# A two-layer trunk with mixture-of-experts: loading the seventh expert's gate and up weights after the first gather

### What does this kernel compute?

```
for l in range(DEPTH):                       # 2
    ...                                      # four mixers
    x = x + mixed @ w_out[l]
    x = x + hier_moe(rms_norm(x, norm_ffn[l]), ...)

def hier_moe(h, ...):                        # 4 groups x 8 experts, 512 tokens
    p_group = softmax(t @ w_group + b_group); g_sel = argmax(p_group)
    logits_e = (t @ w_expert + b_expert)[group g_sel]
    top_p, top_i = top_k(softmax(logits_e), 2)
    ...
    for g in range(N_GROUPS):
        a = einsum('td,edf->tef', t, w_gate[g])      # 1024 x 256 per expert
        u = einsum('td,edf->tef', t, w_up[g])
        act = silu(a) * u * gate[:, g, :, None]
        out = out + einsum('tef,efd->td', act, w_down[g])
```

### Which lines change?

SyncE waits, in each layer, for the arrival of the first gather (expert 0's rows) before it issues the gate and up weights of the seventh expert. These follow the second half of expert 3's weights in the queue as before, and the issues of `load_experts` follow them.

```diff
             def load_second(l):
 
+                sp.wait_ge(moe[l]["gather0"], 16)
                 gate_up(l, 6, 0, fixed(6), None)
 
             def load_experts(l):
```

### What did one profiled run look like?

The page is one execution under the profiler, slowest core; times in us unless marked ns, Lnnn a source line. Parts: engine busy times, 40 slices in busy tenths (PEclk is TensorE's granted clock), DMA queues, the critical chain, the costliest instruction groups (busy, mean ns, idle before and its releaser), DMA issues.

```text
span 1417.4 us, 19655 instructions
## 1 busy us (share of the span) xinstructions
PE 1307.6 (92%) x7572; PEld 799.2 (56%) x7572; DVE 593.8 (42%) x1444; ACT 414.0 (29%) x864; POOL 146.8 (10%) x158
## 2 busy tenths in 40 slices
PE   5999999899998999978699999998999999998883
PEld 5455857677455555545264567586764655555441
DVE  2365438777245222111253653387771542221113
ACT  4331233577032111111145122335750411111110
POOL 0000000000001232222100000000000023332221
PEclk9999999999999999999899999999999999999997
DMA  7111232000867999999852113210029589999996
GB/s 238 60 60 31 90 120 90 1 1 15 347 266 266 405 414 392 417 391 417 320 157 77 31 31 133 77 60 1 1 68 418 207 323 404 417 387 414 386 401 260
DMA packets 101180, 304.59 MB, mean 215 GB/s; under 512 B 24352, under 2 KB 55328, under 8 KB 75872
## 3 DMA queue, kind: packets, MB, share of 16 engines
q1 hardware_dynamic: 89888, 286.51, 52.5%
q0 software_dynamic: 11200, 16.83, 3.3%
HBM read 294.87 MB, written 28.33 MB: 228 GB/s over the span
## 4 chain that ended last, share of the span: by engine, by line
PE 78%; DMA 11%; DVE 4%; SPq 4%; issue 2%; ACT 1%; POOLq 0%; DVEq 0%; POOL 0%; ACTq 0%
PE bank L700 18%; PE bank L996 12%; PE bank L703 9%; PE bank L1105 8%; PE bank L978 6%; DMA area<-moe_w_up 5%; DMA X<-moe_w_up 4%; PE bank L758 4%; PE bank L776 3%; PE bank L966 2%; PE bank L767 2%; SPq L540 2%; SPq L548 2%; PE bank L836 2%; PE bank L886 2%
## 5 line engine op out<-in xcount | busy, mean ns | idle before, releaser
L700 PE MATMUL bank<-area 128*128 128x256 f32 (+3 forms) x896 | 260.3, 448 | 0.0
L996 PE MATMUL bank<-area 128*64 128x256 f32 x1856 | 223.1, 395 | 25.0 <-DMA area<-moe_w_up 23.0
L700 PEld LDWEIGHTS bank<-area 128*128 128x128 f32 x896 | 168.7, 191 | 78.2 <-issue 58.2
L1521 DVE TENSOR_TENSOR area<-bank,C 128x512 f32<-128x512 f32 x78 | 53.9, 692 | 339.8 <-PE bank L966 317.7
L996 PEld LDWEIGHTS bank<-area 128*64 128x64 f32 x1856 | 141.6, 142 | 88.4 <-issue 28.1
L978 PE MATMUL bank<-area 128*64 128x512 f32 x544 | 131.7, 605 | 1.5 <-DVE area L2116 1.5
L703 PE MATMUL bank<-area 128*128 128x512 f32 x288 | 126.4, 595 | 0.0
L1105 PE MATMUL bank<-area 128*128 128x512 f32 x256 | 113.7, 596 | 2.3 <-DVE area L1488 2.3
L1283 ACT ACTIVATE area<-bank 64x256 f32<-64x256 f32 x68 | 25.6, 377 | 303.4 <-PE bank L996 303.4
L1171 POOL DMA_INDIRECT area<-h_rows,area x68 | 69.8, 1026 | 245.7 <-PE bank L966 229.0
L1149 POOL MEMSET area<- 128x1024 f32 x2 | 1.9, 952 | 863.8 <-PE bank L905 863.8
(11 more groups left out here) (290 smaller groups left out, 1488.1 us busy)
## 6 DMA issues: line engine op xcount, KB each, us to landing
area<-moe_w_down SPq DMA_DIRECT2D x68, 1024.0 KB, 22.4
area<-moe_w_gate SPq DMA_DIRECT2D x58, 1024.0 KB, 17.1
area<-moe_w_up SPq DMA_DIRECT2D x58, 1024.0 KB, 21.2
area<-w_in SPq DMA_DIRECT2D x8, 2048.0 KB, 8.0
X<-moe_w_gate SPq DMA_DIRECT2D x10, 1024.0 KB, 26.7
X<-moe_w_up SPq DMA_DIRECT2D x10, 1024.0 KB, 29.3
area<-w_out SPq DMA_DIRECT2D x4, 2048.0 KB, 8.1
area<-y_rows SPq DMA_DIRECT2D x8, 1024.0 KB, 8.0
```

The costliest lines, as they stand in the source:

```text
L700: last = pe.matmul(t[:, 0:n], hT[:, k, c * P:(c + 1) * P], w[:, k, a:a + n], start=(k == 0), stop=(k == KD - 1))
L996: last = pe.matmul(psum[2 + u][SLOTS * j:SLOTS * (j + 1), 0:FF], hgT[:, u, k % 4, SLOTS * (k // 4):SLOTS * (k // 4 + 1)], wgu[i][:, j, k, ...
L1521: return dve.tensor_tensor(o, a, c, ALU.mult)
```

### What were the times without the change?

| | |
|---|---|
| Median of 3 runs | 1424.01 us (1419.88 to 1424.49) |
| The profiled execution: time, span | 1419.18 us, 1417.4 us |
| TensorE busy | 1307.6 us, 92% |
| VectorE, ScalarE, GpSimd busy | 42%, 29%, 10% |
| Chain that ended last | PE 78%, DMA 11%, DVE 4%, SPq 4% |
| of it, DMA `area<-moe_w_up` and `X<-moe_w_up` | 5% and 4% |
| Landing of `moe_w_gate`, `moe_w_up`, `moe_w_down` into `area` (median) | 17.1, 21.2, 22.4 us |
| Landing of a gather of 128 half rows (median) | 6.8 us |

### What happened to the run time?

About level: a run takes 0.39% less time than it did.

The changed kernel takes 1417.26 us (median of 8 runs, 1414.85 to 1421.73) against 1423.9 us for the kernel before (8 runs, 1419.88 to 1424.49). The ratio is 0.9961, with a 95% interval of 0.9947 to 0.9976: some 5.6 us faster (3.4 to 7.5). Here the ratio is that of the means of the runs; the medians lie 6.6 us apart. A second timing on another occasion gave 0.9965 (0.9947 to 0.9984). The profiled execution took 1416.48 us, 2.7 us less than the one of before (1419.18).

The account below looks back on a forecast made before the run. The prediction took the loop from the eighth expert on to be bound by weight transfers. Gains of at most 1.9 us (first layer) and 0 (second) made about 2 us of 1424, hence 1421.5 us, range 1417 to 1426.

Parts of the forecast that it names:

- The gather shares the DMA with the seventh expert's 2 MB: At the hand-over from router to expert loop, the seventh expert's gate and up weights contend with the first gather, taking 5.99 us.
- The 2 MB fit into the idle gap: Before the eighth expert's issue at 449.76 us the DMA idles, share 0.03; the moved transfers need about 5 us there.
- The strongest case for slower: Gather no quicker alone: moved transfers end near 451.5, stream one or two us later a layer, 1427 us; over 0.3% slower: 0.10.
- Whatever moves the start moves the end: From the eighth expert on, the weight stream is saturated (1.02 to 1.03 from 453 us), so its start sets the layer's end.
- The first layer's gain of at most 1.9 us: First layer: filler ends at 442.65 us, first transpose starts at 444.54, so an earlier gather gains at most 1.9 us.
- The second layer's gain of 0: Second layer: rows are there at 1142.57 us, filler ends at 1142.71, so an earlier gather gains nothing.
- 3.8 us for executions whose second layer looks like the first: Both layers' first gathers: perhaps 3.8 us gained in all, in place of about 2 us, if both layers wait alike.
- The outcome called likeliest, within 0.3%: Whole kernel: time within 0.3% of the kernel before, chance 0.66; faster by over 0.3% was given 0.24.

### Why was the prediction right about the mechanism and short of its size?

The main cause. The end of each expert stage follows the end of the first expert's gate and up product, since that releases the eighth expert's load and with it a saturated stream of weights. The change makes that product end earlier in both layers. In the changed layers with the filler as before it started 6.57 to 6.58 us behind the route table (the VectorE write that releases the first gather) and took 3.67 us, every time. In the unchanged layers without a half-clock stretch in the router it started 8.6 to 9.5 us behind the table, and in two of four of them it also took 5.36 or 6.02 us, in part at half clock. The rest of the stage took 244.2 to 245.4 us in the first layer and 246.1 to 246.6 in the second, with the wait or without. Over three unchanged and three changed traces of each layer, the means from the route table to the stage's end fell from 257.7 to 254.8 and from 258.6 to 256.6 us: 4.9 us together, beside the 5.6 us (3.4 to 7.5) and 5.0 us (2.3 to 7.5) of the two timings. Two of the six unchanged layers had a half-clock stretch in the router and no wait behind it; against them the changed layers are no quicker (254.7 and 256.5 us).

Point by point:

- **The gather shares the DMA with the seventh expert's 2 MB: right.** Its chain took 5.99 us before; after the change the weights' issue, which now waits for its landing, came 2.84 us behind its start. The Trainium skill, "DMA: Bandwidth & Descriptors", section "Queues, rings and completion order", says that each DMA engine takes turns between the queues that have work, packet by packet. That fits the measured times, as beside the weights the gather took about twice as long (5.99 us against 2.84); the turns themselves are not seen in these traces.
- **The 2 MB fit into the idle gap: right.** Issued from 441.75 us, they fill 444 to 447 us at 410 GB/s, a stretch in which the DMA was at 8 GB/s before, and the eighth expert's loads follow with a small dip (share 0.84 from 447 to 450 us). The strongest case for slower, a gather no quicker alone, did not come. With the seventh expert's weights held back until the first product was done, and the gap left empty, they cost 4.3 us in the first layer and 5.2 in the second, and the kernel took 1425.53 us, 0.31% more than before (0.12 to 0.50%).
- **Whatever moves the start moves the end: right.** With 7 filler products in place of 5, so that the first product of the changed kernel started 1.7 us later in each layer, the two stages ended 1.4 and 1.9 us later behind the route table. The kernel took 1421.14 us, ratio to the kernel before 1.000 (0.9983 to 1.0017): of the gain nothing was left that this timing can tell from zero.
- **The first layer's gain of at most 1.9 us, the wait of the first transpose behind the filler: nearly right.** The first product came 2.11 us earlier behind the route table in the two first traces (8.69 to 6.58 us).
- **The second layer's gain of 0, as its rows were in before the filler ended: wrong.** This is the step that failed. It was read from one trace in which the second layer's router ran for some 3.4 us at half clock; filler products of 1.77 us took 3.44 us there, the gather began 6.81 us behind the issue of the seventh expert's weights and not 5.13, and it was in after 4.1 us. A second trace of the same kernel had the stretch in the first layer's router and the 6.00 us gather in the second. With the wait in the second layer alone the kernel took 1420.24 us against 1423.05, ratio 0.9977 (0.9963 to 0.9991). The prediction named 3.8 us for executions whose second layer looks like the first, but its sum went by the one trace.
- **Left out of the sum: the clock behind the wait.** In four unchanged layers TensorE stood idle in front of the first transpose, for 1.82, 1.89, 2.12 and 2.27 us. In the two with the longer waits its clock then fell from full to 0.50, to 1.2 of 2.4 GHz, and the first product lost 1.69 or 2.35 us more. In ten changed layers, whose filler runs into the transpose, it did so in none. The Trainium skill, "TensorE: Matmul & The Clock Gate", section "Part 1: The HAM clock gate (the "warmup" mystery)", says that the clock is set by how busy TensorE has been of late and that the number of slow matmuls at a kernel's start differs from run to run of one kernel. That the stretch followed some of the waits and not others fits this, but no run here shows why.

So the forecast of 1421.5 us was 4.2 us above the measured 1417.26, which lies within its range (1417 to 1426) by 0.26 us, less than the timing can tell; that it does is in part luck. The outcome called likeliest, within 0.3%, was not the one that came: 0.39% faster, interval 0.24 to 0.53%.

What stays open: with the wait in the first layer alone the kernel took 1420.51 us, ratio 1.000 (0.9982 to 1.0017), so the first layer's share is seen in the traces only and lies at the edge of what this timing allows. The changed kernel itself was not timed beside the runs with the longer filler, the weights held back and the first layer alone, so their times meet its gain only through the kernel before. The half-clock stretches inside the router began 0.4 to 0.7 us ahead of the issue of the seventh expert's weights (estimates from windows of 1 us); they were seen in two of six unchanged layers and in none of ten changed ones, and nothing here shows that the change has a part in that.

### What carries over to other kernels?

A small transfer that everything waits for should not share the DMA with a large one that is needed much later, above all when the DMA runs empty right behind it; hold the large one back to the landing of the small one, and no further: here 2 MB held past the gap cost 4.3 and 5.2 us. Where a stage is bound by a stream, look for the event that releases the stream, and count an idle TensorE ahead of it twice: the wait (here 1.8 to 2.3 us), and the half clock that may follow (here 1.7 and 2.4 us in two cases of four). Before a wait is called absent in one of two equal stages, compare the clock of both in the trace: a slow stretch just ahead can hide it.

### What was not expected of the hardware?

- The half-clock stretch inside the router, with TensorE busy in all of the time: windows of 1.00 us of 1.00 busy at a clock of 0.50 (436 to 438 us in the second trace of the kernel before). In the first trace TensorE was busy in 0.74 of 1128 to 1129 us and in all of the next 2 us before the clock fell; the changed kernel's router had 0.71 at the same place (430 to 431 us) and kept its clock.
- The wandering of such stretches between executions of one program: the kernel before had one in its second layer's router in one trace and in its first layer's in another, and in both cases it was that layer whose gather was in before the filler ended.
- The gather alone was in after 2.7 to 3.1 us in the eight layers whose weights waited for it, and beside the weights after 6.0 to 6.4 us (5.99, 6.00, 6.31 and 6.37 in the four unchanged layers whose router kept its clock). In the two with half clock in the router it was in after 4.1 us (1138.48 to 1142.57 in the first trace, 442.81 to 446.93 in the second).
